# Prefix passes: a unit's transpose and state matmuls moved within the engines' programs

**Profile.** How to read it: one execution, slowest core, us unless ns; L and a number is a source line. 1 busy time by engine, 2 the same in 40 slices (tenths; PEclk the granted TensorE clock), 3 DMA queues, 4 the chain that set the end, 5 groups by cost and what they waited for, 6 DMA issues and landing times.

```text
span 2641.4 us, 44765 instructions; the slowest of 8 cores (2619.6 to 2641.4 us)
## 1 busy us (share of the span) xinstructions
PE 2328.0 (88%) x15905; PEld 1486.6 (56%) x15905; DVE 1319.7 (50%) x2867; ACT 886.4 (34%) x1528; POOL 658.2 (25%) x718
## 2 busy tenths in 40 slices
PE   3887999979978899966679979799999999999996
PEld 1466886557436565543446634344444777776774
DVE  3667434874226826775432126556301787775003
ACT  2655532551215524543212123233211433332111
POOL 0336422540003814533330221200010111000003
PEclk8999998999989999997879989899999999999998
DMA  8676693346975873348976889999889898666964
GB/s 206 123 147 116 111 160 66 65 81 122 194 141 120 187 134 65 65 140 216 237 189 127 188 170 178 190 179 165 169 154 162 143 179 154 117 126 121 204 121 124
DMA packets 86569, 386.71 MB, mean 146 GB/s; under 512 B 9552, under 2 KB 20048, under 8 KB 58448
## 3 DMA queue, kind: packets, MB, share of 16 engines
q0 software_dynamic: 39888, 268.58, 59.6%
q1 hardware_dynamic: 46464, 115.27, 14.2%
HBM read 609.32 MB, written 43.07 MB: 247 GB/s over the span
## 4 chain that ended last, share of the span: by engine, by line
PE 61%; DMA 16%; DVE 9%; issue 6%; ACT 4%; POOL 2%; SPq 1%; POOLq 1%; DVEq 0%; ACTq 0%
PE psum L885 22%; PE psum L909 12%; PE psum L466 7%; PE psum L549 5%; PE psum L832 4%; DMA t_sj<-sstT 4%; DMA t_xr<-xrb 3%; PE psum L596 3%; PE psum L772 2%; DMA t_x1r<-x_A 2%; DMA t_cvs<-lnrep 2%; DMA t_xst<-xsm 2%; DMA o_sst_s<-t_sj 1%; DMA t_xst<-xl 1%; PE psum L926 1%
## 5 line engine op out<-in xcount | busy, mean ns | idle before, releaser
L885 PE MATMUL psum<-t_h,t_wslot 128*128 128x512 bf16 (+2 forms) x4224 | 705.1, 329 | 34.4 <-DMA t_wslot<-w_up 33.6
L885 PEld LDWEIGHTS psum<-t_h,t_wslot 128*128 128x128 bf16 x4224 | 412.0, 98 | 327.7 <-issue 58.6
L1368 ACT ACTIVATE t_fa<-psum,t_cpk 128x510 f32<-128x510 f32 (+2 forms) x264 | 176.5, 670 | 440.8 <-PE psum L885 333.8
L909 PE MATMUL psum<-t_actT,t_wslot 128*128 128x321 bf16 (+1 forms) x1936 | 321.9, 328 | 1.7 <-DVE t_fa L1934 0.9
L832 PE MATMUL psum<-t_mix,t_wslot 128*128 128x321 bf16 (+1 forms) x1536 | 259.5, 332 | 6.5 <-ACT t_accw L1326 3.1
L909 PEld LDWEIGHTS psum<-t_actT,t_wslot 128*128 128x128 bf16 x1936 | 188.4, 97 | 135.2 <-issue 2.5
L1923 DVE SCALAR_TENSOR_TENSOR t_fa<-psum,t_cpk,t_fa 128x510 f32<-128x510 f32 (+2 forms) x264 | 151.0, 572 | 224.1 <-ACT t_fa L1368 224.1
L832 PEld LDWEIGHTS psum<-t_mix,t_wslot 128*128 128x128 bf16 x1536 | 152.0, 99 | 112.5 <-issue 8.6
L1974 DVE TENSOR_TENSOR t_accf<-t_accf,t_sqf 128x510 f32<-128x510 f32 (+2 forms) x32 | 23.2, 726 | 316.8 <-ACT t_sqf L1392 316.8
L2090 POOL TENSOR_TENSOR t_cacc<-t_cacc,t_caccb 128x512 f32<-128x512 f32 (+2 forms) x88 | 116.4, 1323 | 237.9 <-DVE t_caccb L1516 140.2
L2080 POOL DMA_DIRECT2D t_wslot<-w_up x88 | 48.0, 546 | 450.9 <-PE psum L885 419.7
(11 more groups left out here) (305 smaller groups left out, 3549.4 us busy)
## 6 DMA issues: line engine op xcount, KB each, us to landing
t_wslot<-w_up POOLq DMA_DIRECT2D x88, 1024.0 KB, 11.6
t_wslot<-w_in POOLq DMA_DIRECT2D x76, 1024.0 KB, 9.7
t_wslot<-w_down POOLq DMA_DIRECT2D x64, 704.0 KB, 7.5
t_wslot<-w_out POOLq DMA_DIRECT2D x32, 1024.0 KB, 13.7
t_wslot<-w_v POOLq DMA_DIRECT2D x16, 1024.0 KB, 10.0
t_sj<-sstT SPq DMA_DIRECT2D x32, 512.0 KB, 6.2
o_sst_s<-t_sj SPq DMA_DIRECT2D x32, 512.0 KB, 9.1
t_xst<-xl SPq DMA_DIRECT2D x16, 512.0 KB, 14.6
```

The source lines that it names most:

```text
L885: o = pe.matmul(bk[:, 0:n], W[:, kk * 128:(kk + 1) * 128], h[:, k, c0:c0 + n], start=(k == 0), stop=(k == 15))
L909: o = pe.matmul(bk[ck][:, 0:n], W[:, k * 128:(k + 1) * 128], actT[g][:, kk, c0:c0 + n], start=(kk == 0), stop=(kk == 43))
L1368: a.activation(fa[q][z][:, o0:o0 + w], pb("fconv", g, c, z, ck)[:, 2:2 + w], AF.Identity, bias=fcw[:, ch, 3:4], scale=fcw[:, ch, 2:3]).the ...
```

**Starting point.**

- time, median of 3 runs: 2812.86 us (2631.25 to 2946.97)
- time of the profiled execution: 2642.97 us
- its span, slowest core (core 3): 2641.4 us (cores: 2619.6 to 2641.4)
- TensorE matmul busy: 2328.0 us (88%)
- VectorE / ScalarE / GpSimd busy: 1319.7 / 886.4 / 658.2 us
- TensorE starts pass L2 / stage xA on core 3 at: 155.6 / 263.9 us
- mean granted TensorE clock, by core: 0.947 to 0.954

**Computes.**

```python
h = rms_norm(x, norm_mix_pre)
proj = h @ w_in                       # ... z, xbc (3072 columns), dt
xbc, new_conv = causal_depthwise_conv(xbc, conv_state, conv_w, conv_b)
xbc = silu(xbc)                       # xs | B | C
...
states = einsum("bcsgn,bcsgr,bcsgrp->bcgrpn", B, decay_states, xs * dt)
# the state at a token is the decayed sum of the states of all chunks before it
```

**Modification.** In a pass, T of unit u-3 is issued ahead of the GEMM of unit u instead of T of unit u-2 behind it; St follows the GEMM at a distance of four units instead of three; evT of unit u-3 stands first in VectorE's unit u instead of evT of unit u-2 behind the taps; Stl and the sums of the states on GpSimd (`pool_St7`) come one unit later. What is left over at the end of a pass is one unit longer.

```diff
     def pe_lite(pe, g):
         pe_dt(pe, g)
         for u in range(20):
+            if u >= 3:
+                pe_lite_T(pe, g, u - 3)
             if u % 2 == 0:
                 W = pe_w(pe)
             pe_xunit(pe, g, u, u % 2, W)
...
-            if u >= 2:
-                pe_lite_T(pe, g, u - 2)
-            if u >= 3:
-                pe_lite_St(pe, g, u - 3)
-        for u in (18, 19):
+            if u >= 4:
+                pe_lite_St(pe, g, u - 4)
+        for u in (17, 18, 19):
             pe_lite_T(pe, g, u)
             pe_lite_St(pe, g, u - 1)
         pe_lite_St(pe, g, 19)
     def act_lite(a, g):
...
-            if u >= 4:
-                act_Stl(a, g, u - 4)
+            if u >= 5:
+                act_Stl(a, g, u - 5)
             act_tap0(a, g, u)
...
-        for u in range(16, 20):
+        for u in range(15, 20):
             act_Stl(a, g, u)
     def dve_lite(v, g):
...
         for u in range(20):
+            if u >= 3:
+                dve_evT(v, g, u - 3)
             dve_taps(v, g, u)
...
-            if u >= 2:
-                dve_evT(v, g, u - 2)
             if 3 <= u <= 5:
                 dve_nadd(v, nxt, 0, u - 2)
             if 10 <= u <= 12:
                 dve_nadd(v, nxt, 1, u - 9)
             for p, u0 in ((0, 8), (1, 15)):
                 if u0 < u <= u0 + 4:
                     dve_nout(v, nxt, p, 4 * (u - u0) - 4, 4 * (u - u0))
+        dve_evT(v, g, 17)
         dve_evT(v, g, 18)
         dve_evT(v, g, 19)
     def pool_lite(pl, g):
...
-            if g == "L2" and u >= 8:
-                pool_St7(pl, u - 8)
+            if g == "L2" and u >= 9:
+                pool_St7(pl, u - 9)
...
-            for c in range(12, 16):
+            for c in range(11, 16):
                 pool_St7(pl, c)
```

**Outcome.** The edit cost 1.1% of the run time.

| | before | after |
|---|---|---|
| median of all timed runs | 2812.86 us (5 runs, 2631.25 to 2946.97) | 2772.79 us (5 runs, 2669.92 to 2897.95) |
| comparison, after to before | | ratio 1.0113, 95% interval 1.0067 to 1.0159 |
| time of the profiled execution | 2642.97 us | 2671.30 us |
| its span on core 3 | 2641.4 us | 2669.7 us |
| mean span of the 8 cores, profiled execution | 2632.2 us | 2655.8 us |

The medians mix in executions in which one die ran at a lower granted clock; the ratio leaves those out and says 1.1% slower: the others took 2631.25 and 2644.15 us before, 2669.92 and 2671.30 us after. L1 + L2 is the time from the first matmul of the dt projection of L1 to that of stage xA, read from each core's timeline.

The account below looks back on a forecast made before the run. TensorE was taken to bound the two prefix passes; setbacks of about 3 us and 1.5 to 2 us per pass made about 10 us, taking the profiled 2643 us to 2653 us, with a range of 2628 to 2860 us.

Parts of the forecast that it names:

- The transpose stays where it was on TensorE: TensorE's order in both passes: T(u-3) ahead of GEMM u stands right behind GEMM u-1, as before; only state matmuls change place.
- The state matmuls' waits for ScalarE should stay about the same: TensorE in both passes: waits of 3.0 and 3.0 us should stay about the same, as Stl also comes a unit later.
- The waits behind SiLU stay, and the end of a pass changes by under 1 us: TensorE in both passes: 11.0 us behind ScalarE's SiLU, mostly a pass's first transpose, stay; the tail changes by under 1 us.
- Norm work now lies between the taps and evT, so TensorE falls back: VectorE's norm units: an addition (1.77 us) and an output (2.24 us) now precede the evT that the next transpose needs.
- About 10 us in two passes: TensorE's total setback from norm work in units 9 to 12 and 16 to 19, both passes: about 10 us.
- the two present terms: TensorE setback per pass: about 3 us of 4.0 in units 9 to 12, 1.5 to 2 of 2.24 in 16 to 19.
- its way to over 2% slower: Norm work stops TensorE in eight norm units of both passes, 4.0 us each, 64 us, giving 2707 us; chance of outcome 0.06.
- Within 2%: Whole kernel: time stays within 2% of before; chance 0.89.

**Why the prediction had the mechanism and not the size.**

The main cause of the loss is the place of evT, the VectorE instruction that empties the PSUM bank of a unit's transposes: the change puts it behind the norm additions and outputs of its unit, and the next unit's transpose, with the GEMM behind it in TensorE's order, waits for that bank. With evT put back and everything else left as changed the kernel was as fast as before (ratio 0.9998, interval 0.998 to 1.0016); with evT alone moved it was 1.0131 times as long (1.0096 to 1.0166). The passes below are the two prefix passes L1 and L2 together. Each has norm work in three groups of its 20 units: 3 to 5, 9 to 12 and 16 to 19.

- **The transpose stays where it was on TensorE.** Right. "Ahead of the GEMM of unit u" and "behind the GEMM of unit u-1" are the same place; what the change does on TensorE is only to shift the state matmuls.
- **The state matmuls' waits for ScalarE should stay about the same.** Wrong as a reading of the waits, right for the time. On core 3 they grew from 6.0 to 11.7 us, and to 16.4 us with evT put back; yet in that kernel the two passes took 219.8 us against 219.4 before, for the waits for evT shrank in turn.
- **The waits behind SiLU stay, and the end of a pass changes by under 1 us.** Right. On core 3 those waits went from 11.0 to 10.2 us; from the last GEMM of a pass to the next stage TensorE took 10.8 us before and 11.3 after (mean of the cores and passes).
- **Norm work now lies between the taps and evT, so TensorE falls back.** Right in kind. Transposes waited 28.2 us for evT instead of 16.4 on core 3.
- **About 10 us in two passes.** This is the step that failed, by a factor of two: the passes became 20.7 us longer (median of the cores). The sum had no term for units 3 to 5, where an addition stands in the unit just as well; with evT behind the norm work ("late") in those alone the passes took 5.5 us more. For units 9 to 12 it had 6 us, and 8.3 were measured with evT late there alone; for units 16 to 19 it had 3 to 4 us, and 6.9 were measured in the same way.
- **What the two present terms lacked.** The sum was made of plain durations and took each group as one setback. First, the setback comes back within a group. With evT late in units 16 to 19 alone, three transposes in a row of L1 on core 3 waited 2.12, 0.42 and 1.81 us, where none had waited before. The prediction had a wait at every unit only in its way to over 2% slower, at 4.0 us each and 64 us in all, which was far too much. Second, a longer wait can also cost clock: behind a wait of 2.05 us in L2 of the changed kernel a GEMM ran at a granted clock of 0.67 of full speed and took 5.36 us instead of 3.71. The two levels are 1.2 and 2.4 GHz, so it ran partly at the lower one; before the wait TensorE had been at 1.00. That GEMM is then late for the taps, VectorE itself waits 1.19 us for them, and the transpose behind the next GEMM waits 3.34 us. Third, a small one: VectorE's norm addition and output take 3.88 us together where they took 3.63 (last section).
- **How much of each.** By the traces of the kernels before and after, as means over the eight cores, the passes grew by 21.1 us: the transposes' waits for evT by 12.0 (16.4 to 28.4), the state matmuls' for ScalarE by 5.6, TensorE's busy time for the same instructions by 5.1 (182.1 to 187.2), while the waits behind SiLU fell by 1.3. So waiting is the larger part. The busy time grew as the clock fell: the granted clock over L1 and L2 on core 3 was 0.92 and 0.93 before and 0.91 in both after. With evT late in units 16 to 19 alone the busy time did not grow on the mean of the cores (182.0 us): that group's loss is waiting. VectorE's busy time grew by 2.6 us, which can show only within these waits. This is an account of one execution of each kernel; no run isolates the clock.
- **Inside the stated range of no change.** "Within 2%" held (ratio 1.0113), but 2653 us, 0.4% over the profiled execution, was too close to no change: the measured ratio times the same 2643 us is 2673 us. The wide range up to 2860 us held the median of all runs, which says nothing of the change.
- **What stays open.** The cores' mean span in the profiled execution grew by 23.6 us, close to the passes' 20.7 us; the metric, which takes the slowest core, by 1.1% or about 30 us. The interval (0.67% to 1.59%, 18 to 42 us) includes the passes' share. With evT alone moved it was similar: over the executions that its ratio counts (three, against ten of before) the cores' mean span grew by 26.6 us, near the passes' 24.2, and the slowest core's by 32.6. Why the slowest core loses more than the passes was not shown.

The Trainium skill, "TensorE: Matmul & The Clock Gate", section "Part 1: The HAM clock gate (the "warmup" mystery)", says that the array runs at half rate by default, at 1.2 GHz, and that activity releases it to 2.4 GHz. The trace agrees in that the granted clock was 0.67 over the GEMM behind the wait of 2.05 us and 1.00 over the next one.

**What to carry to other kernels.**

An instruction that hands a buffer back to the bounding engine belongs ahead of background work in its engine's order; "first in the next unit" means "behind everything that is left of this one". When costing such a move, go through every unit that has background work, not only those where the profile already shows a wait; count the wait at every unit of a group and not once for the group; and add what the TensorE work behind the longer waits loses in clock. Waits that grow need not cost: compare the length of the stage, not the sum of one kind of wait (with evT put back, the waits for ScalarE rose from 6.0 to 16.4 us and the passes stayed at 219.8 us against 219.4).

**What the runs showed of the hardware that was not expected.**

The place of evT also changed the speed of other instructions. In L1 before, evT (which reads PSUM) stood between the taps and the norm addition, and GpSimd's addition of the unit's two halves started beside it, ahead of the norm addition. GpSimd and VectorE in L1 before, unit 12:

```profile
119.11 1.26 POOL L2090 TENSOR_TENSOR t_cacc<-t_cacc,t_caccb 128x511 f32<-128x511 f32 x1 [4.13 <-DVE t_caccb L1516]
```

```profile
119.49 1.97 DVE L1465 TENSOR_TENSOR t_nq<-t_nq 128x1024 f32<-128x1024 f32 x1
121.38 1.66 DVE L1475 SCALAR_TENSOR_TENSOR t_hL<-t_xst,t_cpk,t_nrs 128x256 bf16<-128x256 f32 x4
```

After the change the norm addition follows the taps at once. VectorE in L1 after, unit 11:

```profile
116.64 1.21 DVE L1465 TENSOR_TENSOR t_nq<-t_nq 128x1024 f32<-128x1024 f32 x1
117.77 2.67 DVE L1475 SCALAR_TENSOR_TENSOR t_hL<-t_xst,t_cpk,t_nrs 128x256 bf16<-128x256 f32 x4
```

GpSimd in L1 after, the same unit and the next one without norm work:

```profile
116.87 2.10 POOL L2091 TENSOR_TENSOR t_cacc<-t_cacc,t_caccb 128x511 f32<-128x511 f32 x1 [2.01 <-DVE t_caccb L1516]
...
128.15 1.26 POOL L2091 TENSOR_TENSOR t_cacc<-t_cacc,t_caccb 128x511 f32<-128x511 f32 x1 [2.01 <-DVE t_caccb L1516]
```

The GpSimd addition took 2.10 us when the norm addition had started ahead of it, and 1.26 us when it started first or had no norm work beside it. The norm addition took 1.97 us when it started second and 1.21 when it started first. So of the two the one that starts second is the longer one. Norm addition and outputs together took 3.63 us before and 3.88 after.

The Trainium skill, "SBUF — State Buffer", section "SBUF: two separate sides", says that VectorE and GpSimd share a pair of SBUF ports as an exclusive lock, taken for a whole instruction by whichever starts first, among other cases when VectorE has two SBUF inputs and the GpSimd instruction reads SBUF. The trace agrees with that reading: VectorE's norm addition started 0.23 us ahead of the GpSimd addition and ended at 117.85; 1.26 us from there would be 119.11, and the GpSimd addition ended at 118.97. No run isolated it.
